# Half of each tile's output rows normalised by VectorE in place of ScalarE and GpSimd

## What was changed

Rows 2 and 3 of tiles 0 to 5 go to VectorE, in two passes, as those of the last tile did before; tile 6 stays with ScalarE and GpSimd. VectorE does one of the two rows ahead of its four `glu` evictions and one behind them. ScalarE's second `final` moves ahead of `lnv_out`, and its evictions of u and za no longer have a normalisation of x between them. In the last tile GpSimd makes all window sums ahead of any output row, and VectorE takes the pooling among the convolution's evictions. In tile 1 the products and evictions of the tile behind are in another order.

```diff
 pf_groups, pe (tile order)
+        if k > 1:
+            order += pw, gl of b
+        order += u of k
         if k == 1:
-            u;  then for k > 0: pw, gl;  then for k != 1: u
+            order += gl of 0, za of 1, pw of 0
...
+        def on_dve(n):
+            return n % 4 >= 2 and n // 4 != NT - 2
+        def rank(n):
+            return sum(on_dve(i) == on_dve(n) for i in range(n + 1))
...
 act
                 sig_out(k, 0)
                 sig_out(k, 1)
-                if b >= 1:
-                    final(4 * (b - 1) + 2)
                 sig_out(k, 2)
                 sig_out(k, 3)
-                if b >= 1:
-                    final(4 * (b - 1) + 3)
...
                 u_out(k, 0)
-                if more and k != 1:
-                    norm_x(nx + 1 if k == 0 else nx + 2)
-                u_out(k, 1)
-                u_out(k, 2)
-                u_out(k, 3)
+                if k == 0:
+                    norm_x(nx + 1)
+                for j in range(1, 4):
+                    u_out(k, j)
...
+                    if k > 1:
+                        norm_x(nx + 2)
+                    for j in range(4):
+                        za_out(k, j)
...
                         final(4 * b)
+                        final(4 * b + 1)
                         for j in range(4):
                             lnv_out(k, j)
 dve
-            def last_times_g(i):
-                ft, _, mv, _, _, _, _, _, _, _ = fslot(4 * (NT - 1) + i)
+            def times_g(n):
+                ft, _, mv, _, _, _, _, _, _, _ = fslot(n)
...
                 e.scalar_tensor_tensor(out=ft, in0=ft, scalar=mv[:, 0:1], in1=gpbt[:, 0:D],
                                        op0=ALU.subtract, op1=ALU.mult).then_inc(S["timesg"], 1)
...
+                if b >= 1:
+                    times_g(4 * (b - 1) + 2)
+                    plus_b(4 * (b - 1) + 2)
                 glu(k, 0)
                 glu(k, 1)
                 glu(k, 2)
                 glu(k, 3)
+                if b >= 1:
+                    times_g(4 * (b - 1) + 3)
+                    plus_b(4 * (b - 1) + 3)
...
 dve, last tile
+                    pooled_out(k, 0)
+                    conv_out(k, 0)
+                    pooled_out(k, 1)
+                    for i in range(1, 4):
                         conv_out(k, i)
+                    pooled_out(k, 2)
                     residual(b, 0)
                     residual(b, 1)
-                    pooled_out(k, 0)
                     conv_norm(k)
-                    pooled_out(k, 1)
-                    pooled_out(k, 2)
                     pooled_out(k, 3)
...
 pool
-                if b >= 1:
-                    affine(4 * (b - 1) + 2)
-                if b >= 1:
-                    affine(4 * (b - 1) + 3)
...
                 window_sums(k, 1)
-                if not more:
-                    rs_f(4 * b)
-                    affine(4 * b)
                 window_sums(k, 2)
                 window_sums(k, 3)
...
                     rs_f(4 * b + 2)
+                    rs_f(4 * b + 3)
                     affine(4 * b + 1)
             b = NT - 1
+            rs_f(4 * (b - 1))
+            affine(4 * (b - 1))
```

More of the change, by code:

```diff
@@ L76, in pf_groups @@
             order += [("gate", 0, 0), ("gate", 0, 1)]
+        if k > 1:
+            order += [("pw", b, j) for j in range(4)] + [("gl", b, j) for j in range(4)]
+        order += [("u", k, j) for j in range(4)]
         if k == 1:
[L78 to L82, removed]
+            order += [("gl", 0, j) for j in range(4)] + [("za", 1, j) for j in range(4)]
+            order += [("pw", 0, j) for j in range(4)]
         if k < NT - 1:
-            order += [(kind, k, j) for kind in ("za", "zb", "cv") for j in range(4)]
+            order += [(kind, k, j) for kind in ("za", "zb", "cv") for j in range(4) if (kind, k) != ("za", 1)]
             if k > 0:
@@ L320, in store @@
                 if i < 2:
-                    e.wait_ge(S["aff"], n + 1)
+                    if on_dve(n):
+                        e.wait_ge(S["affd"], 2 * rank(n))
+                    else:
+                        e.wait_ge(S["aff"], rank(n))
                     e.dma_start(out=y[n * 128:(n + 1) * 128, :], in_=ft).then_inc(S[st], 16)
@@ L324, in store @@
                     for h in range(2):
-                        e.wait_ge(S["affd"], 2 * (i - 2) + h + 1)
+                        e.wait_ge(S["affd"], 2 * rank(n) + h - 1)
                         e.dma_start(out=y[n * 128:(n + 1) * 128, h * 512:(h + 1) * 512],
@@ L551, in pe @@
                         ins.then_inc(S["gmod"], 1)
-                    for j in range(4):
-                        in_proj("u", k, j, j)
-                if k > 0:
+                if k > 1:
                     pointwise(b)
@@ L557, in pe @@
                         group_linear(b, g)
-                if k != 1:
-                    for j in range(4):
-                        in_proj("u", k, j, j)
+                for j in range(4):
+                    in_proj("u", k, j, j)
+                if k == 1:
+                    for g in range(4):
+                        group_linear(b, g)
                 if k < NT - 1:
@@ L563, in pe @@
                         in_proj("za", k, j, 4 + j)
+                    if k == 1:
+                        pointwise(b)
                     if k == 0:
@@ L682, in final @@
                 ft, _, _, _, rs, nm, _, _, _, _ = fslot(n)
-                e.wait_ge(S["f_nm"], n + 1)
+                e.wait_ge(S["f_nm"], rank(n))
                 e.activation(out=ft, in_=ft, func=AF.Identity, bias=nm, scale=rs).then_inc(S["fin"], 1)
@@ L734, in act @@
                     norm_x(nx + 1)
-                if k == 1:
-                    for j in range(4):
-                        lnv_out(b, j)
                 if k == 0:
@@ L753, in act @@
                     norm_x(nx + 3)
-                if k == 1:
-                    norm_x(nx + 2)
                 if more:
-                    za_out(k, 0)
-                    za_out(k, 1)
+                    if k > 1:
+                        norm_x(nx + 2)
+                    for j in range(4):
+                        za_out(k, j)
+                    if k == 1:
+                        for j in range(4):
+                            lnv_out(b, j)
+                        norm_x(nx + 2)
                     if k > 0:
                         norm_x(nx + 3)
-                    za_out(k, 2)
-                    za_out(k, 3)
                     for j in range(4):
@@ L790, in act @@
                         lnv_out(k, j)
-                if b >= 0:
                     final(4 * b + 1)
@@ L943, in residual @@
                     if last is not None:
-                        e.wait_ge(S["fin"], last + 1)
+                        if on_dve(last):
+                            e.wait_ge(S["affd"], 2 * rank(last))
+                        else:
+                            e.wait_ge(S["fin"], rank(last))
                     e.bn_aggr(out=mv, in_=st.rearrange("p a b -> p (a b)")).then_inc(S["f_mv"], 1)
@@ L956, in rs_last, with plus_b @@
                                     op0=ALU.mult, op1=ALU.mult).then_inc(S["f_nm"], 1)
-            def last_times_g(i):
-                ft, _, mv, _, _, _, _, _, _, _ = fslot(4 * (NT - 1) + i)
-                e.wait_ge(S["f_mv"], 4 * (NT - 1) + i + 1)
+            def times_g(n):
+                ft, _, mv, _, _, _, _, _, _, _ = fslot(n)
+                if n == 2:
+                    e.wait_ge(S["d_gpb"], 16)
+                e.wait_ge(S["f_mv"], n + 1)
                 e.scalar_tensor_tensor(out=ft, in0=ft, scalar=mv[:, 0:1], in1=gpbt[:, 0:D],
                                        op0=ALU.subtract, op1=ALU.mult).then_inc(S["timesg"], 1)
[L964 to L967, removed]
+            def plus_b(n):
+                ft, _, _, _, rs, _, _, _, _, _ = fslot(n)
+                e.wait_ge(S["f_rs"], n + 1)
+                e.wait_ge(S["timesg"], rank(n))
                 for h in range(2):
@@ L1095, in dve @@
                     gate_row()
[L1096 to L1099, removed]
-                if more:
[L1101 to L1105, removed]
-                    pooled_out(k, 0)
-                    if k == 1:
-                        fold(4)
-                        fold(5)
-                    pooled_out(k, 1)
-                    if k == 1:
-                        fold(6)
-                        fold(7)
+                if k == 1:
+                    for g in range(4):
+                        ya_out(b, g)
+                    fold(0)
+                    fold(1)
+                    pooled_out(k, 0)
+                    fold(2)
+                    fold(3)
+                    stats_x(nx + 2)
+                    for mo in range(4):
+                        yb_out(b, mo)
+                    pooled_out(k, 1)
+                    stats_x(nx + 3)
+                    for kc in range(4, 8):
+                        fold(kc)
+                else:
```

(41 more changed lines are left out.)

## The program it belongs to

```python
mod = silu(c) @ w_ada + b_ada;  shift, scale, gate = split(mod, 3)
h   = LN(x) * (1 + scale) + shift
u, z_a, glu, z_b = split(h @ w_in + b_in)            # 512, 512, 1024, 512 columns
y_a = (GroupLinear(CausalMultiPool(u) - u) + b_pool) * ls * silu(z_a)   # trailing windows 2, 4, 8, 16
v   = DWConv31(glu[:512] * sigmoid(glu[512:])) + b_dw
y_b = (silu(LN(v) * g_c + b_c) @ w_pw + b_pw) * silu(z_b)
y   = concat(y_a, y_b) @ w_out + b_out
out = LN(alpha * x + gate * y) * ln_post_g + ln_post_b
```

## Where the time went without the edit

| | us |
|---|---|
| time, median of 3 runs (lowest to highest) | 602.98 (601.33 to 602.99) |
| the profiled execution, its time | 601.34 |
| its span on the slowest core (all cores 591.2 to 599.8) | 599.8 |
| TensorE busy | 518.9 (87%) |
| VectorE busy | 365.1 (61%) |
| GpSimd busy | 332.5 (55%) |
| ScalarE busy | 287.9 (48%) |

### Profiler output for the unedited kernel

How to read it: one execution, slowest core, us unless ns; L and a number is a source line. 1 busy time by engine, 2 the same in 40 slices (tenths; PEclk the granted TensorE clock), 3 DMA queues, 4 the chain that set the end, 5 groups by cost and what they waited for, 6 DMA issues and landing times.

```text
span 599.8 us, 12485 instructions; the slowest of 8 cores (591.2 to 599.8 us)
## 1 busy us (share of the span) xinstructions
PE 518.9 (87%) x4121; PEld 264.8 (44%) x4121; DVE 365.1 (61%) x562; ACT 287.9 (48%) x385; POOL 332.5 (55%) x360
## 2 busy tenths in 40 slices
PE   0049999979899989999999999899999999998770
PEld 0044456425444464345544554346444644653230
DVE  3985627538798246853677257825783486362867
ACT  3333367144636545728563744646473747334130
POOL 6230360106757752886268643876388548466683
PEclk9978899979999999999999999899999999999695
DMA  8999999961543791249134952378226622641213
GB/s 169 198 168 184 216 234 164 189 216 56 95 105 101 193 231 25 83 143 282 36 72 143 283 71 37 103 227 201 35 90 205 132 36 85 207 153 21 103 70 140
DMA packets 68177, 82.50 MB, mean 138 GB/s; under 512 B 29937, under 2 KB 52081, under 8 KB 67986
## 3 DMA queue, kind: packets, MB, share of 16 engines
q1 hardware_dynamic: 57794, 64.46, 41.0%
q0 software_dynamic: 10320, 17.24, 17.4%
HBM read 64.57 MB, written 16.78 MB: 136 GB/s over the span
## 4 chain that ended last, share of the span: by engine, by line
POOL 23%; PE 23%; DMA 13%; issue 12%; ACT 10%; DVE 9%; SPq 8%; DVEq 0%; POOLq 0%; ACTq 0%
PE pF L437 14%; POOL fball L1227 7%; DMA win<-w_in 6%; POOL fball L1229 5%; SPq L351 4%; DMA arena<-arena 4%; SPq L345 4%; ACT hT L635 3%; ACT arena L677 3%; PE pF L505 3%; PE pF L459 2%; DVE arena L926 2%; PE pF L482 2%; POOL scr L1199 2%; DMA hT<-xn 2%
## 5 line engine op out<-in xcount | busy, mean ns | idle before, releaser
L437 PE MATMUL pF<-hT,win 128*128 128x512 bf16 x1280 | 283.5, 382 | 10.9 <-DMA win<-w_in 6.1
L437 PEld LDWEIGHTS pF<-hT,win 128*128 128x128 bf16 x1280 | 125.1, 98 | 164.4 <-issue 18.6
L505 PE MATMUL pF<-wout,arena 128*128 128x512 bf16 x448 | 107.8, 384 | 3.0 <-DVE wout L991 1.7
L613 ACT ACTIVATE xn<-xin,lstat 128x1024 bf16<-128x1024 f32 x29 | 36.0, 1241 | 79.3 <-POOL lstat L1178 77.8
L1227 POOL TENSOR_TENSOR fball<-fball,gpbt 128x1024 f32<-128x1024 f32 x28 | 65.8, 2351 | 14.9 <-ACT fball L684 14.9
L1229 POOL TENSOR_TENSOR fball<-fball,gpbt 128x1024 f32<-128x1024 f32 x28 | 66.0, 2357 | 4.0
L505 PEld LDWEIGHTS pF<-wout,arena 128*128 128x128 bf16 x448 | 43.3, 99 | 54.7 <-issue 6.3
L1199 POOL TENSOR_TENSOR scr<-ubuf 128x527 f32<-128x527 f32 x32 | 34.9, 1090 | 57.2 <-DVE arena L887 31.6
L887 DVE SCALAR_TENSOR_TENSOR arena<-scr,ubuf 128x512 bf16<-128x512 f32 x32 | 22.1, 690 | 70.8 <-POOL scr L1203 32.6
L684 ACT ACTIVATE fball<-fball,fstat 128x1024 f32<-128x1024 f32 x28 | 34.6, 1234 | 40.9 <-POOL fstat L1188 40.9
L844 DVE SCALAR_TENSOR_TENSOR vsrc<-pF,colt,arena 128x512 bf16<-128x512 f32 x32 | 35.4, 1138 | 23.9 <-ACT arena L642 12.8
(11 more groups left out here) (141 smaller groups left out, 679.5 us busy)
## 6 DMA issues: line engine op xcount, KB each, us to landing
fball<-x SPq DMA_DIRECT2D x30, 512.0 KB, 7.5
xin<-x SPq DMA_DIRECT2D x29, 512.0 KB, 8.5
y<-fball SPq DMA_DIRECT2D x28, 512.0 KB, 3.1
win<-w_in POOLq DMA_DIRECT2D x5, 1024.0 KB, 50.7
v<-vsrc SPq DMA_DIRECT2D x64, 68.0 KB, 2.6
arena<-arena SPq DMA_DIRECT2D x64, 64.0 KB, 2.4
wout<-w_ada POOLq DMA_DIRECT2D x4, 512.0 KB, 17.5
arena<-w_ada POOLq DMA_DIRECT2D x4, 512.0 KB, 27.7
```

The source lines that it names most:

```text
L437: ins = e.matmul(bk[:], lhsT=win[:, kc, m * 128:(m + 1) * 128], rhs=hT[:, kc, :], start=(kc == 0), stop=(kc == 7))
L505: e.matmul(bk[:], lhsT=lhs, rhs=wout[:, kc, h * 512:(h + 1) * 512], start=(kc == 0), stop=False)
L613: e.activation(out=dst, in_=xt[0:np_, :], func=AF.Identity, bias=nm[0:np_, :], scale=rs[0:np_, :]).then_inc(S["xn"], 1)
```

## Measured

The edit cost 3.5% of the run time.

The changed kernel takes 623.73 us (median of 4 runs) against 602.19 us: ratio 1.0347, 95% interval 1.0311 to 1.0382. It is slower, and outside the forecast range of 582 to 606 us. One of the four runs (635.23 us) was slow, the cores of one die running at a lower granted clock, and the ratio is that of the other three.

What follows compares the result with a forecast made beforehand. The prediction took TensorE as the limit, waiting only in short gaps in the steady tiles. Steady tiles, last tile and tile 1 summed to 603 - 3 - 7 - 1 = 592 us, range 582 to 606.

Steps and rivals of the forecast that it cites:

- Two rows of 2.7 us, 5.4 us a tile: Steady tiles: VectorE's two rows ahead of the pointwise evictions, less 1.92 us idle, start u about 3.5 us later in six tiles.
- The 2.7 us of a row: Steady tiles: price of one VectorE row, two passes over 1,024 columns at 0.68 us per 512 columns.
- the steady tile's sum: Steady tiles: u's later start against gains in transposes and short gaps; near even, -0.5 us a tile, -3 us in all.
- the transposes were to gain 3 us: Steady tiles: stores and loads start earlier, out of the transposes' way; 11.5 us from first issue to modulation becomes 3 us less.
- TensorE's short gaps 1 us: Steady tiles: about 1 us of TensorE's short gaps goes as well.
- The last tile was to gain 7 us: Last tile: with window sums first, 6 us less from pooling's 5.26 us wait and what follows, 1 us less of slow matmuls.
- Tile 1 was to gain 1 us: Tile 1: the 3.6 us wait for the convolution's activation goes, of which 1 us is counted, since the folds come later.
- Slower by over 0.3%: Whole kernel, chance 0.19: transposes gain nothing and each of six tiles pays 3.5 us; 603 + 21 - 8 = 616 us.

## Afterwards

### Why the prediction was wrong

The main cause of the 21.5 us: VectorE's two extra rows stand in its queue ahead of evictions that TensorE waits for. Moving these two rows behind the evictions, and nothing else, brings the kernel from 623.7 to 582.7 us, under the 602.5 us of the kernel before. The other parts of the change together are a gain: with the rows given back to ScalarE and GpSimd, the kernel takes 589.7 us. So the rows cost 34 us where the change puts them, and give back 7 us behind the evictions.

Point by point (times of a tile are means over the eight cores of one traced execution):

- Two rows of 2.7 us, 5.4 us a tile, less 1.92 us of VectorE's idle time, were to start the u product 3.5 us later. This is the step that failed, by its size; the mechanism was right. With the rows behind the evictions a steady tile takes 60.7 us, ahead of them 68.1: their place costs 7.3 us a tile, not 3.5. Three things make the difference. The first row runs beside GpSimd's multiply and add of another row and takes 5.4 us, so the two rows last 8.2 us. The group products wait for VectorE too, 1.5 us in the tile that was read, ahead of u's 3.0 us. And u then starts at a low clock (next point). With GpSimd's part of that row cut to one column, the first row takes 2.8 us and the kernel 602.1 us, so the collision is worth up to 21.7 us.
- The 2.7 us of a row came from a VectorE pass that reads one operand from PSUM, while the new passes read both from SBUF. By luck the price holds for a row that runs alone (1.28 and 1.41 us). Beside GpSimd it does not, and the kernel before showed this: in its last tile such a row took 8.3 us beside GpSimd and 2.7 us alone.
- TensorE's clock was left out of the steady tile's sum. In the five tiles where u waited 2.8 to 3.0 us, behind shorter waits, its first products ran at a granted clock of 0.50 or 0.51, about 2 us a tile more. With both rows behind, the clock stays at 1.00 there.
- Against that, the transposes were to gain 3 us and TensorE's short gaps 1 us, so that a tile came out near even. From first issue to the modulation the transposes took 8.1 to 8.7 us in the steady tiles of the traced core, in place of 8.4 to 14.2. But with both rows behind, in the faster kernel, they took 8.5 to 13.1 us again, so this gain went with the longer tile and did not shorten one. What the reorderings gave a steady tile is 2.2 us with the rows behind the evictions (62.9 to 60.7 us) and 1.9 us with the rows on ScalarE and GpSimd, where the forecast needed 4.
- The last tile was to gain 7 us. It gained 8.9 us from tile 7's convolution to the end: the output products start 5.2 us earlier, counted from there, and run at full clock.
- Tile 1 was to gain 1 us. It did not: from the start to tile 1's mark the kernel took 165.8 us before and 170.2 after, and 169.3 to 170.3 us in the four variants of the changed kernel that were run, which all keep the new order of tile 1. The 3.6 us wait for the activation stands there still, as 3.9 us. What else makes this stretch longer is not known.
- Slower by over 0.3% was given a chance of 0.19, and priced at 616 us if each tile paid the 3.5 us in full and the transposes gained nothing. The first half of that came true, dearer by the collision and the clock. The profile spoke for it: TensorE had no slack in the steady tiles, and VectorE had no gap behind the one of 1.92 us until u's banks were free.

Added up, the eight cores' mean time went up by 23 us: 4.4 to tile 1's mark, 27.5 in the steady tiles and tile 7, less 8.9 at the end. The forecast had 1, 3 and 7 us less.

Of the 7.3 us a tile, the waits and the slow products account for 6.5 in the tile that was read; the rest was not separated. Which of the reorderings gives the steady tiles their 1.9 us was not tried separately. Open too: a gap of 3.6 us in the last tile's convolution, for which the profile names no cause and that some of the other runs show as well.

### What to carry to other kernels

When work moves to an engine with idle time, ask which evictions stand behind it in that engine's queue, and who waits for those: a busy share of 61% says nothing of that place. Put such work behind the evictions that feed the bottleneck; here the same instructions cost 34 us in one place and gave 7 us in the other. Price an operation from a row with the same operands and the same neighbours: the last tile of the kernel before had one, at 8.3 us beside GpSimd and 2.7 us alone. And count a wait of TensorE with the slow products that follow it.

### What the runs showed of the hardware

VectorE and GpSimd hold each other up when both operands of VectorE's instruction lie in SBUF. In the steady tiles the pass over 1,024 columns takes 1.26 to 1.29 us alone and 2.00 to 2.45 us beside GpSimd; the two halves that follow take 1.41 to 1.42 us alone and 3.30 to 3.31 us beside its add; GpSimd's add takes 2.35 to 2.37 us alone and 3.15 us beside VectorE. VectorE's statistics (one operand, from SBUF) took 0.67 to 0.68 us with GpSimd's multiply running, as without.

The Trainium skill, "SBUF — State Buffer", section "Who interferes with whom", says that a VectorE instruction with two SBUF inputs contends with a GpSimd instruction that reads SBUF, and that the pair of ports which they share is an exclusive lock. The trace agrees: each instruction is longer by nearly what was left of the other engine's when it began. The pass that began at 256.11 us, 0.9 us ahead of the end of GpSimd's multiply, was 0.7 us longer than alone; GpSimd's add, begun 0.9 us ahead of the end of that pass, 0.8 us; and the halves, begun 2.1 us ahead of the end of that add, 1.9 us together.
